# Two-megabyte loads with 16 KB rows for the FFN weights of a diffusion-transformer block

### What is the reference?

```python
mod = silu(c) @ w_ada + b_ada                       # six vectors of 2048
h = rms_norm(x, g_mix_pre) * (1 + sc1) + sh1        # the same for ctx
p = h @ w_in                                        # queries, keys, values, conv channels
y = concat([global_attn(p), window_attn(p), short_conv(p)]) @ w_out
x = x + gt1 * rms_norm(y, g_mix_post)
h2 = rms_norm(x, g_ffn_pre) * (1 + sc2) + sh2
f = (silu(h2 @ w_gate) * (h2 @ w_up)) @ w_down      # (2048, 5632), (2048, 5632), (5632, 2048)
out = x + gt2 * rms_norm(f, g_ffn_post)
```

### What does the change do?

Gate and up now run in two column groups, 4096 and 1536. A load of the first holds one chunk of 128 rows by 4096 columns, 2 MB with 16 KB per partition; one of the second holds two chunks, 1.5 MB, whose rows stay 6 KB. The first 24 chunks of w_down become 12 loads of 2 MB: the hidden rows are dealt out so that a partition takes two neighbouring rows of w_down, 16 KB in one piece, and the transposes of gate and up read every other column to match. These loads go to seven slots of 2 MB, most of them made of two old slots of 1 MB; the other 20 chunks of w_down go to five slots of 1 MB, the last two in halves as before. The first group's product takes four banks of PSUM for gate and four for up, where it took two, and gate and up share one SBUF buffer (both) before they are turned.

```diff
-GROUPS = ((0, 2048), (2048, 2048), (4096, 1536))
-U_D = U_G + 2 * KC * len(GROUPS)
-U_LAST = U_D + FFN // P - 2
+GROUPS = ((0, 4096, 1, 4), (4096, 1536, 2, 2))
+GATE_AT, UP_AT = (U_G, U_G + 2 * KC), (U_G + KC, U_G + 2 * KC + KC // 2)
+U_D = U_G + 3 * KC
+DOWN = FFN // P
+PAIRS = 12
+U_ONE = U_D + PAIRS
+U_LAST = U_ONE + DOWN - 2 * PAIRS - 2
 U_END = U_LAST + 4
...
-HID_BANK = (2, 0)
-HID_TURN = (4, 6)
+HID_BANK = ((4, 0), (4, 6))
...
-SLOT_LIVES = ([(s, U_KV, U_END, WIDE_LAST[s // 2]) for s in range(5)] +
-              [(s, U_KV, U_D + 29 - 4 * n, WIDE_LAST[s // 2]) for n, s in enumerate((5, 6, 7))] +
+SLOT_LIVES = ([(s, U_KV, U_G, WIDE_LAST[s // 2]) for s in range(8)] +
...
-              [(s, U_Q + 2, U_D + 17 - 4 * n, "kv_used") for n, s in enumerate((11, 12, 13))] +
-              [(9, U_Q + 3, U_D + 5, "ada_first_used")] +
-              [(s, U_O + 6, U_D + 1, "attended") for s in (14, 15)] + [(s, U_G + 2, U_D, "gate_used") for s in (8, 10)])
+              [(s, U_Q + 2, U_G, "kv_used") for s in (11, 12, 13)] + [(9, U_Q + 3, U_G, "ada_first_used")] +
+              [(s, U_O + 6, U_G, "attended") for s in (14, 15)])
+BROAD_LIVES = ((20, U_ONE, (0, 1)), (21, U_ONE, (2, 3)), (22, U_ONE, (4, 5)), (23, U_ONE, (6, 7)),
+               (24, U_D + 7, (12, 13)), (25, U_D + 3, "gate_used"), (26, U_D + 1, "h2_made"))
+LAST_SLOTS = ((9, U_D + 8), (11, U_D + 9), (14, U_D + 9), (15, U_D + 10), (12, U_D + 11))
...
+        broad_at = [R_STAGE + 16384 * n for n in range(4)] + [R_T, R_STAGE + 65536, R_X]
...
-        v_down = a["w_down"].rearrange("(k p) n -> p k n", p=P)
+        v_down = a["w_down"].rearrange("(j p i) n -> p j i n", p=P, i=2)
...
-                    g, k = divmod(u - U_G, KC)
-                    n, width = GROUPS[g // 2]
-                    load(to[:, 0:width], (v_gate, v_up)[g % 2][:, k, n:n + width])
+                elif u < GATE_AT[1]:
+                    g, k = divmod(u - U_G, KC)
+                    load(to[:, :], (v_gate, v_up)[g][:, k, 0:2 * D])
+                elif u < U_D:
+                    g, q = divmod(u - GATE_AT[1], KC // 2)
+                    src = (v_gate, v_up)[g][:, 2 * q:2 * q + 2, 2 * D:FFN]
+                    load(to[:, 0:3 * HALF].rearrange("p (i n) -> p i n", i=2), src)
+                elif u < U_ONE:
+                    load(to[:, :].rearrange("p (i n) -> p i n", i=2), v_down[:, u - U_D, :, :])
                 elif u < U_LAST:
-                    load(to[:, :], v_down[:, u - U_D, :])
+                    j, i = divmod(u - U_ONE, 2)
+                    load(to[:, :], v_down[:, PAIRS + j, i, :])
...
             def turn_both(b, g):
                 pe.wait_ge(up_kept if b else gate_kept, g + 1)
...
-                    last = nc.tensor.transpose(psf[:, n:n + P], both[b][:, P * i:P * i + P], ident[:])
+                    last = nc.tensor.transpose(psf[:, n:n + P], both[:, 256 * (i // 2) + i % 2:256 * (i // 2) + 256:2], ident[:])
...
+            def hidden(b, g):
+                _first, width, chunks, banks = GROUPS[g]
+                units = KC // chunks
+                for q in range(units):
+                    w = arrived((UP_AT if b else GATE_AT)[g] + q)
+                    for i in range(chunks):
+                        k = chunks * q + i
+                        last = halves(HID_BANK[g][b], h2[:, k, :], w[:, width * i:width * i + width], width, k == 0, k == KC - 1,
+                                      banks)
+                    last.then_inc(unit_used, 1)
+                    if q == 0 and (b or g):
+                        turn_both(1 - b, g - 1 + b)
...
-            for u in range(U_D, U_LAST):
+            for u in range(U_D, U_ONE):
+                if u == U_D:
+                    pe.wait_ge(hid_done, 1)
+                w = arrived(u)
+                for i in range(2):
+                    k = 2 * (u - U_D) + i
+                    last = halves(F_BANK, hid[:, k, :], w[:, D * i:D * i + D], D, k == 0, False)
+                last.then_inc(unit_used, 1)
+                if u == U_D:
+                    turn_both(1, 1)
```

More of the change, by code:

```diff
@@ L103 @@
 UNIT_TAKES = ([1.7] * KC + [6.4] * 4 + [8.7, 10.1, 10.1, 8.4] + [0.6] * KC + [0.7] * 7 + [2.0] * 8 + [0.7] +
-              [1.0] * 3 + [0.6] * (KC - 3) + [0.6] * (U_END - U_G))
+              [1.0] * 3 + [0.6] * (KC - 3) + [1.2] * (2 * KC) + [0.9] * KC + [1.2] * PAIRS + [0.6] * (U_LAST - U_ONE) + [0.4] * 4)
 ADA_TAKES, KEYS_TAKE = 0.8, 5
@@ L114, in load_size @@
         return 3.0 if u < TT else 2.0
-    if u < U_Q or U_O <= u < U_G or u >= U_D:
-        return 1.0 if u < U_LAST else 0.5
-    return QC / D if u < U_O else GROUPS[(u - U_G) // (2 * KC)][1] / D
+    if u >= U_G:
+        return 0.5 if u >= U_LAST else 1.0 if u >= U_ONE else 1.5 if GATE_AT[1] <= u < U_D else 2.0
+    return QC / D if U_Q <= u < U_O else 1.0
 def expected():
@@ L147, in rings @@
     gates = {"x_used": used["w", KC - 2], "kv_used": used["w", U_Q - 1], "ada_first_used": used["w", U_A + 2],
-             "attended": used["w", U_ATT + 7], "gate_used": used["w", U_O + 2]}
+             "attended": used["w", U_ATT + 7], "gate_used": used["w", U_O + 2], "h2_made": used["w", U_G - 1] + 4}
     lives = [[s, place["w", first] - 1, place["w", end], ("life", gate),
@@ L153, in rings @@
             continue
+        if item == ("w", U_G):
+            ends = {v[0]: v[3] for v in lives}
+            for s, end, halves in BROAD_LIVES:
+                if halves in gates:
+                    gate, when = halves, gates[halves]
+                else:
+                    gate = max(ends[half][1] for half in halves)
+                    when = used["w", gate]
+                lives.append([s, n - 1, place["w", end], ("life", gate), when])
+            for s, gate in LAST_SLOTS:
+                lives.append([s, place["w", U_ONE] - 1, place["w", U_END], ("life", gate), used["w", gate]])
         life = min((v for v in lives if v[1] < n < v[2]), key=lambda v: v[4])
@@ L210, in hybrid_block @@
                     [R_T + 16384, R_T, R_T + 8192, R_X + 32768, R_RAWB] + [R_X + 8192 * n for n in range(4)])
-        stage = [sb(f"stage{n}", [P, 2048], at) for n, at in enumerate(stage_at)]
+        broad_at = [R_STAGE + 16384 * n for n in range(4)] + [R_T, R_STAGE + 65536, R_X]
+        stage = ([sb(f"stage{n}", [P, 2048], at) for n, at in enumerate(stage_at)] +
+                 [sb(f"broad{n}", [P, 4096], at) for n, at in enumerate(broad_at)])
         wide = [sb(f"wide{n}", [P, 2 * D], R_STAGE + 16384 * n) for n in range(WIDE)]
@@ L253, in hybrid_block @@
         pick = sb("pick", [P, 4, 2, OWN], R_X + 28672)
-        x1 = sb("x1", [P, HALF], R_X + 12288)
-        yg = sb("yg", [P, HALF], R_X + 16384)
-        junk = sb("junk", [P, HALF], R_X + 20480)
+        junk = sb("junk", [P, HALF], R_X + 12288)
+        x1 = sb("x1", [P, HALF], R_X + 16384)
+        yg = sb("yg", [P, HALF], R_X + 20480)
         grow2 = sb("grow2", [P, HALF], R_X + 24576)
         h2 = sb("h2", [P, KC, OWN], R_T + 24576)
-        both = [sb(f"both{n}", [P, HALF], R_T + 28672 + 4096 * n) for n in range(2)]
+        both = sb("both", [P, D], R_T + 28672)
         hid = sb("hid", [P, FFN // P, OWN], R_T + 36864)
-        sg = sb("sg", [P, KC, OWN], R_X + 40960)
+        sg = sb("sg", [P, 2 * KC, OWN], R_X + 40960)
         fjunk = sb("fjunk", [P, HALF], R_X + 45056)
@@ L466, in _ @@
                     sp.wait_ge(g_row, 2)
+                elif n == "h2_made":
+                    sp.wait_ge(h2_t, 2)
                 to = stage[s]
@@ L482, in _ @@
                     load(to[:, :], v_out[:, u - U_O, :])
+                elif u < GATE_AT[1]:
+                    g, k = divmod(u - U_G, KC)
+                    load(to[:, :], (v_gate, v_up)[g][:, k, 0:2 * D])
                 elif u < U_D:
-                    g, k = divmod(u - U_G, KC)
-                    n, width = GROUPS[g // 2]
-                    load(to[:, 0:width], (v_gate, v_up)[g % 2][:, k, n:n + width])
+                    g, q = divmod(u - GATE_AT[1], KC // 2)
[3 more added lines that the diff above has]
+                    load(to[:, :].rearrange("p (i n) -> p i n", i=2), v_down[:, u - U_D, :, :])
                 elif u < U_LAST:
-                    load(to[:, :], v_down[:, u - U_D, :])
+                    j, i = divmod(u - U_ONE, 2)
+                    load(to[:, :], v_down[:, PAIRS + j, i, :])
                 else:
                     b, k = divmod(u - U_LAST, 2)
-                    src = v_down[:, U_LAST - U_D + k, :].rearrange("p (h b n) -> p h b n", h=2, b=2)[:, :, b, :]
+                    src = v_down[:, DOWN // 2 - 1, k, :].rearrange("p (h b n) -> p h b n", h=2, b=2)[:, :, b, :]
                     load(to[:, 0:HALF].rearrange("p (h n) -> p h n", h=2), src)
@@ L707, in _ @@
             load_table(3, ACT.Silu)
-            for g, (first, width) in enumerate(GROUPS):
-                n = width // 4
-                act.wait_ge(unit_used, U_G + 2 * KC * g + KC)
```

(55 more changed lines are left out.)

### What did one profiled run look like?

One profiled execution on the slowest core, in us unless ns is written; L12 is line 12 of the kernel. 1 busy time (PEld: TensorE's weight loads), 2 busy tenths in 40 slices (PEclk: granted clock), 3 DMA queues, 4 the chain that ended last, 5 costly groups with the idle time before them and its releaser, 6 DMA issues.

```text
span 915.8 us, 6359 instructions; the slowest of 8 cores (909.2 to 915.8 us)
## 1 busy us (share of the span) xinstructions
PE 634.2 (69%) x2725; PEld 228.0 (25%) x2725; DVE 212.9 (23%) x215; ACT 98.9 (11%) x153; POOL 19.5 (2%) x27
## 2 busy tenths in 40 slices
PE   0567569988679866769877776666666666665665
PEld 0132114433244422226322312111112221111111
DVE  0011014575666565146411200010001000000001
ACT  1552007010000020224100100000000010000000
POOL 3000000000400000000000000000000000000000
PEclk9776859997888788999999899999999999999999
DMA  8999999999999999999999999999999999999995
GB/s 267 329 330 335 334 297 309 330 328 322 331 324 337 330 327 334 318 331 330 341 330 340 339 341 325 341 335 345 330 335 338 328 336 338 339 331 336 310 333 190
DMA packets 47227, 298.17 MB, mean 326 GB/s; under 512 B 5164, under 2 KB 6872, under 8 KB 20576
## 3 DMA queue, kind: packets, MB, share of 16 engines
q1 hardware_dynamic: 46160, 296.80, 97.5%
q10 hardware_dynamic: 656, 0.95, 0.3%
q0 software_dynamic: 384, 0.03, 0.0%
HBM read 296.71 MB, written 0.52 MB: 325 GB/s over the span
## 4 chain that ended last, share of the span: by engine, by line
DMA 87%; PE 7%; DVE 3%; SPq 2%; ACT 1%; issue 0%; ACTq 0%; DVEq 0%
DMA stage<-in_w_ada 19%; DMA stage<-in_w_up 17%; DMA stage<-in_w_down 14%; DMA stage<-in_w_in 11%; DMA wide<-in_w_ada 11%; DMA stage<-in_w_gate 10%; DMA stage<-in_w_out 4%; PE PS L1021 3%; DMA rows<-in_b_ada 2%; SPq L468 2%; PE PS L1043 2%; PE PS L1110 1%; DVE acc L779 1%; DVE acc_gate L779 1%; PE PS L1212 0%; PE PS L1248 0%
## 5 line engine op out<-in xcount | busy, mean ns | idle before, releaser
L1021 PE MATMUL PS<-stage,h 128*64 128x512 f32 (+1 forms) x768 | 171.6, 572 | 85.0 <-DMA stage<-in_w_up 49.0
L1071 PE MATMUL PS<-stage,xT 128*128 128x512 f32 x320 | 149.7, 630 | 27.9 <-DMA stage<-in_w_in 26.8
L1021 PE MATMUL PS<-stage,hid 128*64 128x512 f32 x336 | 81.4, 605 | 48.2 <-DMA stage<-in_w_down 48.2
L1021 PEld LDWEIGHTS PS<-stage,h 128*64 128x64 f32 x768 | 48.2, 137 | 205.0 <-DMA stage<-in_w_up 80.4
L1071 PEld LDWEIGHTS PS<-stage,xT 128*128 128x128 f32 x320 | 64.2, 203 | 111.9 <-issue 92.0
L779 DVE SCALAR_TENSOR_TENSOR acc<-stage,sil,acc 128x2048 f32<-128x2048 f32 x30 | 70.7, 2355 | 34.0 <-DMA stage<-in_w_ada 31.9
L1043 PE MATMUL PS<-wide,silp 128*32 128x512 f32 x256 | 50.3, 926 | 39.1 <-DMA wide<-in_w_ada 38.3
L987 DVE COPY both<-PS 128x1024 f32<-128x1024 f32 (+1 forms) x3 | 3.4, 1135 | 245.1 <-PE PS L1021 245.1
L1021 PEld LDWEIGHTS PS<-stage,hid 128*64 128x64 f32 x336 | 20.5, 136 | 108.1 <-DMA stage<-in_w_down 79.8
L1021 PE MATMUL PS<-stage,own 128*64 128x384 f32 x128 | 28.2, 567 | 21.8 <-DMA stage<-in_w_in 21.8
L779 DVE SCALAR_TENSOR_TENSOR acc_first<-stage,sil,acc_first 128x2048 f32<-128x2048 f32 x15 | 35.4, 2357 | 21.9 <-DMA stage<-in_w_ada 21.8
(11 more groups left out here) (170 smaller groups left out, 324.5 us busy)
## 6 DMA issues: line engine op xcount, KB each, us to landing
stage<-in_w_ada SPq DMA_DIRECT2D x64, 1024.0 KB, 27.8
stage<-in_w_down SPq DMA_DIRECT2D x42, 1024.0 KB, 21.7
wide<-in_w_ada SPq DMA_DIRECT2D x16, 2048.0 KB, 30.6
stage<-in_w_gate SPq DMA_DIRECT2D x32, 1024.0 KB, 34.0
stage<-in_w_up SPq DMA_DIRECT2D x32, 1024.0 KB, 34.6
stage<-in_w_in SPq DMA_DIRECT2D x32, 768.0 KB, 25.1
stage<-in_w_out SPq DMA_DIRECT2D x16, 1024.0 KB, 32.1
stage<-in_w_gate SPq DMA_DIRECT2D x16, 768.0 KB, 26.9
```

The costliest lines, as they stand in the source:

```text
L1021: last = mm(PS[half_rows(h), bank + b, 0:n], x, w[:, c:c + n], start=start, stop=stop)
L1071: last = mm(PS[:, bank, :], xT[:, k, P * t:P * t + P], w[:, BANK * i:BANK * i + BANK], start=(k == 0), stop=(k == KC - 1))
```

### How long did it take before?

| what | value |
|---|---|
| time, median of 2 runs | 918.77 us (917.14 to 920.4) |
| profiled execution: its time, span of the slowest core | 917.98 us, 915.8 us |
| spans of the 8 cores | 909.2 to 915.8 us |
| busy: TensorE, VectorE, ScalarE | 634.2, 212.9, 98.9 us |
| DMA moved | 298.17 MB, mean 326 GB/s |

### Faster or slower?

New time over old: 0.9972, so close to no change.

The changed kernel takes 915.56 us (median of 43 runs, 911.99 to 920.62), the kernel before 918.13 us (median of 42, 915.08 to 922.08). The ratio is 0.9972, 95% interval 0.9963 to 0.9982: faster by 0.28%, 2.6 us. The profiled execution took 915.93 us, with spans of 904.8 to 914.1 us on the eight cores.

The account below looks back on a forecast made before the run. The prediction took weight loads by DMA to bound the kernel. Savings of 1.2 us for gate and up and 1.6 us for w_down, against some 0.5 us lost on five slots, gave 917 us, range 911 to 923.

Parts of the forecast that it names:

- the weight loads bound the kernel: Whole kernel: DMA is 87% of the chain, engines 97% busy or more where the change acts; TensorE has room in w_down.
- rows of 16 KB move the same bytes a little faster: Gate, up and w_down: w_ada's 16 KB rows moved 337 GB/s, 8 KB rows 335 and 330; 2 to 3 us saved.
- The size of the gate term: Gate and up, 67 MB: 337 against 335 GB/s saves 1.2 us of 200.
- The size of the w_down term: w_down, 25 MB in longer rows: 337 against 330 GB/s saves 1.6 us of 76.
- the loss for five slots: End of w_down: last 20 chunks run about 5 MB ahead; seven more loads at that pace cost some 0.5 us.
- six slots of 2 MB would bridge the wait for h2: Change to gate: 12 MB of slots available before h2; 14 us at 335 GB/s takes 4.7 MB, so they should last.
- The strongest way to the other side: Changes to gate and to single chunks: queue waits for slot pairs, 4 MB start 12 us late, 931 us; no separate chance.

Follow-up runs that it names:

- the three experiments: Changed kernel with 2 MB loads of 8 KB rows (1.0017 of the kernel before), 4 KB gate and up rows (1.006), or 1 MB loads (1.0007).

### Why was the prediction right, and which of its terms were mis-sized?

The main cause of the measured gain of 0.28% (918.13 to 915.56 us) is the length of the rows. The changed kernel with its rows cut back to 8 KB, the size, slots and order of its loads kept, took 1.0017 times the time of the kernel before (interval 1.0005 to 1.0029), where with 16 KB rows it takes 0.9972 (0.9963 to 0.9982). These two ratios come from different chips, and that a ratio carries over was not tested. On one and the same chip, though, loads and slots of the changed kernel with 8 KB rows gained nothing over the kernel before, and with 4 KB rows for gate and up the ratio was 1.006 (1.0042 to 1.0078). There w_down with rows of 16 KB moved 343.3 GB/s in the mean of eight cores, and 336.6 and 335.4 with rows of 8 KB; about half of this difference showed in equal loads of the same runs too.

- **That the weight loads bound the kernel, so that only their rate or an empty queue could move the time: right.** After the change DMA is still 80% of the chain that ended last (87% before), and on the slowest core the DMA engines are 98 to 100% busy throughout the FFN, but for 20 us from 840 us on (93%). TensorE became busier from 540 to 680 us (97.6 us on the slowest core, 90.5 on the slowest core of before), and the time fell all the same.
- **That rows of 16 KB move the same bytes a little faster, read off the w_ada stage, which had such rows already: right in its direction, and the step that carried the forecast.** In the mean of eight cores gate and up went from 337.1 to 340.3 GB/s from 540 to 680 us. A packet of the trace is one row: with 8 KB rows, 47.37 MB came in 5785 packets beside the small ones. The rates fit a fixed cost for each row. By the changed kernel and the one before, a row of 16 KB takes 262,144/340.25 = 770.4 ns of one of the sixteen engines (16 KB times 16 engines over the rate) and two of 8 KB 777.6 ns: 7 ns for the further row. On the chip that ran the shorter rows, four rows of 4 KB took 792.0 ns at 331.0 GB/s and two of 8 KB 775.3 at 338.1: 8 ns for each further row. These are estimates from the rates. The Trainium skill says in "DMA: Bandwidth & Descriptors", under "Why small descriptors are slow (HBM only)", that each packet carries a fixed overhead on the bus inside the DMA engine. The traces agree in sign; whether the cost lies there or in the HBM was not tried.
- **The size of the gate term: too small.** It was put at 1.2 us, from 337 against 335 GB/s on one core. From the means of eight cores, 67 MB take 199.1 us at 337.1 GB/s and 197.2 at 340.25: 1.9 us. The w_ada stage could not have given that size. In the mean of eight cores it moved 338.1 GB/s before the change, 0.3% above gate and up, which is worth 0.6 us.
- **The size of the w_down term: too large.** It was put at 1.6 us, from 330 GB/s on one core between 775 and 865 us. That window reaches past 840 us, where the DMA engines rest for a moment in both kernels: the DMA share of that core from 840 to 860 us is 0.93 before, and that of the slowest core after is 0.93 as well. Ahead of it, from 775 to 840 us, the eight cores moved 335.6 GB/s before and 338.5 after. For 25 MB that is 0.6 us. So the two terms erred in opposite ways, and that their sum, 2.5 us, is where the forecast of 2 to 3 us had it is luck. With the loss for five slots, the forecast as a whole was a gain of 1.8 us (918.77 to 917), and 2.6 us were measured.
- **That six slots of 2 MB would bridge the wait for h2: right.** From 500 to 514 us the DMA share was 1.00 before and after, at 335 GB/s, and the first gate load was issued at the same time (462.5 and 462.6 us, means of eight cores). The strongest way to the other side, 4 MB of transfers that start late for 12 us, did not happen.
- **That the last twenty chunks of w_down, on five slots, would cost some 0.5 us: not seen on its own.** The first store of the output came 163.4 us after the first w_down load (means of eight cores), and 163.9 us in the kernel before. That is about the row gain of w_down, with no visible loss. The new slots with rows of 8 KB were 1.0017 (2 MB loads) and 1.0007 (1 MB loads, interval 0.9992 to 1.0022) times the time before, so a cost of the slots of some 0.2%, by the first interval up to 0.3%, may exist under the gain. What makes the first of these exceed 1 stays open.

That fewer, larger loads gave the gain was the strongest rival. The Trainium skill's page "DMA: Bandwidth & Descriptors", section "Bandwidth" under "Measured", has loads issued from GpSimd on one core, the other core of its pair idle, at an efficiency of 78% for 1 MB and 97% for 16 MB. Here SyncE issues the loads, eight cores load at once, and the loads queue behind one another: in the changed kernel a gate load landed 36 us after its issue, though 2 MB take 6.2 us at 338.5 GB/s. The step from 1 to 2 MB did nothing: 2 MB loads of 8 KB rows moved 338.1 GB/s, 1 MB loads of the same rows 338.5, on the same chip and in the same slots. In the last 1536 columns of gate and up, whose rows stayed 6 KB while their loads were halved in number, the rate was 333.8 GB/s before and 332.5 after.

### What carries over to other kernels?

In a kernel whose DMA engines hardly ever rest, look for bytes that can be taken in longer rows: here 8 KB to 16 KB was worth 0.9% of the rate in the stretch, and 8 KB to 4 KB cost 2.1%. Dealing the rows of a contraction out so that a partition takes two neighbouring rows of the matrix doubles the row length without any more arithmetic. To size such a change, take the mean of all cores over windows that hold only the loads in question, since one core or a window that reaches into a low queue is off by as much as the effect, and compare stretches that the change leaves alone, which moved by up to 0.6% over 140 us and by 1.4% over 20 us here.

### What did the runs show of the hardware that was not expected?

The granted clock of TensorE fell with the change, from 0.97 to 0.84 of its full 2.4 GHz from 540 to 680 us, mean of eight cores, and the time fell all the same. TensorE now takes 2 MB at a time and waits for the next. In the timeline of w_down after (core 3: start, us, engine, line, idle before), units of the same sixteen matmuls take two lengths:

```profile
815.16 3.65 PE L1050 MATMUL PS<-broad,hid 128*64 128x512 f32 x16 [2.01 <-DMA broad<-in_w_down]
...
821.30 5.35 PE L1050 MATMUL PS<-broad,hid 128*64 128x512 f32 x16 [2.49 <-DMA broad<-in_w_down]
827.00 3.65 PE L1050 MATMUL PS<-broad,hid 128*64 128x512 f32 x16 [0.34 <-DMA broad<-in_w_down]
```

The first and the third got 1.00 of the clock, the second 0.68, a mix of the levels of 1.2 and 2.4 GHz; it had waited 2.49 us, the first 2.01. A unit of 5.35 us is still shorter than the 6.2 us in which 2 MB land at 338.5 GB/s, so the next load hides it. What made the clock fall is not shown: in the three experiments, with loads of 1 and of 2 MB in the same slots, it was 0.91 from 540 to 680 us.

Two chips, as they are taken to be, differ by 1% in the rate of the same loads: the 16 KB rows of w_ada, untouched by any of these kernels, moved 338.1 and 338.5 GB/s from 60 to 80 us in the kernels before and after, and 341.9 to 342.9 in the three experiments. The kernel before took 918.13 us on the one side and 909.21 on the other. A difference of 0.28% can be read only against runs on the same chip.
